# A two-layer encoder: transposed input, first products split by token tile, router logits token-major

**Trace summary.** One profiled execution on the slowest core, in us unless ns is written; L12 is line 12 of the kernel. 1 busy time (PEld: TensorE's weight loads), 2 busy tenths in 40 slices (PEclk: granted clock), 3 DMA queues, 4 the chain that ended last, 5 costly groups with the idle time before them and its releaser, 6 DMA issues.

```text
span 1889.3 us, 63648 instructions
## 1 busy us (share of the span) xinstructions
PE 1813.7 (96%) x29088; PEld 1607.9 (85%) x29088; DVE 732.3 (39%) x1806; ACT 369.2 (20%) x858; POOL 2.9 (0%) x12
## 2 busy tenths in 40 slices
PE   7999988999999999998898999999999999999997
PEld 6887877577776888787758999999999999999996
DVE  6975745201111496754523222222322232222224
ACT  5443412101001634342111000000000000000000
POOL 0000000000000000000000000000000000000000
PEclk9999999999999999999999999999999999999999
DMA  7323222524444323221366999999999999999992
GB/s 293 125 95 112 90 69 96 205 100 148 152 160 162 106 98 112 103 98 55 126 256 244 408 400 404 413 406 405 400 413 403 407 406 409 405 402 405 412 404 108
DMA packets 55081, 473.03 MB, mean 250 GB/s; under 512 B 5264, under 2 KB 5552, under 8 KB 20944
## 3 DMA queue, kind: packets, MB, share of 16 engines
q1 hardware_dynamic: 37744, 292.04, 39.9%
q10 hardware_dynamic: 16880, 177.18, 23.1%
q0 software_dynamic: 368, 2.64, 0.3%
HBM read 470.77 MB, written 1.06 MB: 250 GB/s over the span
## 4 chain that ended last, share of the span: by engine, by line
PE 91%; DVE 4%; issue 2%; ACT 2%; DMA 1%; SPq 0%; DVEq 0%; ACTq 0%
PE bank L1052 29%; PE bank L976 14%; PE bank L812 10%; PE bank L485 8%; PE bank L864 8%; PE bank L886 4%; PE bank L826 3%; PE bank L844 3%; PE bank L646 2%; PE bank L1003 1%; PE bank L1042 1%; PE bank L625 1%; DMA ring<-in_w_in 1%; PE bank L635 1%; PE bank L597 1%
## 5 line engine op out<-in xcount | busy, mean ns | idle before, releaser
L1052 PE MATMUL bank<-arena,ring 128*64 128x88 f32 x8192 | 334.6, 240 | 0.0
L1052 PEld LDWEIGHTS bank<-arena,ring 128*64 128x64 f32 x8192 | 321.4, 137 | 0.0
L1998 DVE TENSOR_TENSOR arena<-arena,bank 128x88 f32<-128x88 f32 x224 | 55.0, 246 | 548.2 <-ACT arena L1342 548.2
L1342 ACT ACTIVATE arena<-bank 128x88 f32<-128x88 f32 (+1 forms) x246 | 63.0, 256 | 935.7 <-PE bank L1052 742.0
L1052 PE MATMUL bank<-arena 128*64 128x88 f32 x6144 | 245.2, 239 | 0.6 <-DVE arena L2041 0.6
L1052 PEld LDWEIGHTS bank<-arena 128*64 128x64 f32 x6144 | 236.9, 137 | 1.5 <-issue 0.8
L812 PE MATMUL bank<-xT,ring 128*128 128x256 f32 x1024 | 227.6, 381 | 0.0
L812 PEld LDWEIGHTS bank<-xT,ring 128*128 128x128 f32 x1024 | 192.8, 190 | 30.0 <-issue 4.4
L976 PE MATMUL bank<-arena,ring 128*64 128x88 f32 x4096 | 178.1, 239 | 2.8 <-issue 2.8
L976 PEld LDWEIGHTS bank<-arena,ring 128*64 128x64 f32 x4096 | 167.3, 137 | 7.3 <-issue 3.0
L485 PE MATMUL bank<-xT,ring 128*128 128x256 f32 x736 | 165.5, 387 | 3.3 <-DMA ring<-in_w_in 2.5
(11 more groups left out here) (401 smaller groups left out, 1497.7 us busy)
## 6 DMA issues: line engine op xcount, KB each, us to landing
ring<-in_moe SPq DMA_DIRECT2D x66, 1536.0 KB, 9.6
ring<-in_moe ACTq DMA_DIRECT2D x62, 1536.0 KB, 10.0
arena<-in_moe SPq DMA_DIRECT2D x49, 1536.0 KB, 9.8
arena<-in_moe ACTq DMA_DIRECT2D x47, 1536.0 KB, 9.4
ring<-in_ffn SPq DMA_DIRECT2D x22, 1536.0 KB, 6.4
ring<-in_w_gate SPq DMA_DIRECT2D x32, 1024.0 KB, 5.0
ring<-in_w_in SPq DMA_DIRECT2D x14, 1536.0 KB, 6.5
ring<-in_w_branch SPq DMA_DIRECT2D x8, 1024.0 KB, 4.9
```

The costliest lines, as they stand in the source:

```text
L1052: last = mm(bank[c:c + STRIP, g * CAP:(g + 1) * CAP], w[:, at:at + STRIP], rhs[:, kt, :], start=(kt == 0), stop=(kt == KT - 1), skip_group ...
L1342: f(ff_sl[:, i % 2, 0:n], bank[:, 0:n], ACT.Silu).then_inc(S["h_silu"], 1)
L1998: tt_(ACTIVE_H[:, i, :], ff_sl[:, s % 2, 0:CAP], bank[:, CAP:2 * CAP], ALU.mult)\
```

**Old kernel.**

| | before |
|---|---|
| time, median of 3 runs | 1892.32 us (1888.81 to 1892.98) |
| the profiled execution, its own time | 1891.1 us |
| its span in the profile | 1889.3 us |
| TensorE busy, share of the span | 1813.7 us, 96% |
| VectorE busy | 732.3 us, 39% |
| ScalarE busy | 369.2 us, 20% |
| chain of waits that ended last | PE 91%, DVE 4%, issue 2%, ACT 2%, DMA 1% |

**Task.**

```python
for l in range(DEPTH):
    p = x @ w_in[l] + b_in[l]
    ...
    for n in range(N_BRANCH):
        merged = merged + jax.nn.sigmoid(x @ w_gate[l, n] + b_gate[l, n]) * (branches[n] @ w_branch[l, n])
    x = layer_norm(ALPHA * x + merged @ w_out[l], ln1_g[l], ln1_b[l])
    if l % 2 == 0:
        ff = swiglu(x, ffn_w1[l // 2], ffn_w3[l // 2], ffn_w2[l // 2])
    else:
        ff = moe_swiglu(x, moe_router[l // 2], moe_w1[l // 2], moe_w3[l // 2], moe_w2[l // 2])
    x = layer_norm(ALPHA * x + ff, ln2_g[l], ln2_b[l])

def moe_swiglu(x, router, w1, w3, w2):
    logits = (t @ router).astype(jnp.float32)
    top_val, top_idx = lax.top_k(logits, TOP_K)
    probs = jax.nn.softmax(top_val, axis=-1)
    combine = jnp.sum(jax.nn.one_hot(top_idx, N_EXPERTS, dtype=jnp.float32) * probs[..., None], axis=1)
    for e in range(N_EXPERTS):
        out = out + combine[:, e:e + 1] * swiglu(t, w1[e], w3[e], w2[e])
```

**Patch.** The input is handed over transposed and loaded straight to `xT` in two halves of the width, each ahead of one tile of the first weight unit; the first transposes and their copies are gone. The constants are reordered, so that a small early part is loaded first and the rest after the first copy of projection results. At the norms the first consumer is split by token tile: half of the first tile's products stand between the transposes of the two tiles, the rest behind them; ScalarE copies the first tile to `xT` before it takes the second tile's root. The router's products have the tokens as stationary operand, so that logits come out token-major; the choice of experts is made ahead of the weights, and the weights after the number of passes. Some PSUM banks are renumbered.

```diff
+        def wait_xT(eng, call, tt, kt):
+
+            if kt % 4 == 0 and not tt:
+                eng.wait_ge(S["xT_ready"], 4 * (call - 1) + kt // 4 + 1)
+            elif kt % 2 == 0 and tt:
+                name, value = ("xT_ready", 4 * (call - 1) + 3) if kt < 4 else ("xT_ready_dve", 2 * (call - 1) + 1)
+                eng.wait_ge(S[name], value + kt % 4 // 2)
 
...
+            def transposed_x(call, ready, beside):
+
                 for tt in range(TT):
                     for hf in range(2):
                         ready(tt, hf)
                         if tt and hf:
-                            b = open_bank(("xT", call, tt, hf), "xT_ready_dve", 2 * call + 2)
+                            b = open_bank(("xT", call, tt, hf), "xT_ready_dve", 2 * call)
                         else:
-                            b = open_bank(("xT", call, tt, hf), "xT_ready", 4 * call + (4 if tt else hf + 1) - 2)
+                            b = open_bank(("xT", call, tt, hf), "xT_ready", 4 * (call - 1) + (4 if tt else hf + 1))
                         for k in range(4):
                             last = nc.tensor.transpose(b[:, k * P:(k + 1) * P],
                                                        x_tok[:, tt, (4 * hf + k) * P:(4 * hf + k + 1) * P], ident)
-                        fill(last)
+                        fill(last, ("xT", call, tt, hf))
+                    if tt == 0:
+                        beside(0, range(0, 4))
+                beside(0, range(4, KT))
+                beside(1, range(KT))
+
+            def project_first(tt, kts):
+
+                w = unit_wait(pe, ("in", 1, 0))
+                if tt == 0 and kts[0] == 0:
+                    open_bank(("in", 1, 0), "p_ready", bank=6)
+                for kt in kts:
+                    wait_xT(pe, 2, tt, kt)
+                    for j in range(2):
+                        last = mm(banks[6][:, j * T + tt * P:j * T + (tt + 1) * P], w[:, j, kt * P:(kt + 1) * P],
+                                  xT[:, kt, tt * P:(tt + 1) * P], start=(tt == kt == j == 0), stop=(kt == KT - 1),
+                                  skip_group_check=True)
+                if tt:
+                    fill(last, ("in", 1, 0))
+                    unit_ends(("in", 1, 0), "bank_filled")
+
+            def hidden_first(tt, kts):
+
+                u0 = first_ff[0]
+                for i in range(2):
+                    if tt == 0 and kts[0] == 0:
+                        pe.wait_ge(slot_loaded[i], 16 * slot_uses(u0 + i))
+                    for g in range(2):
+                        for kt in kts:
+                            if i == g == 0:
+                                wait_xT(pe, 1, tt, kt)
+                            last = mm(banks[6 + i][:, g * T + tt * P:g * T + (tt + 1) * P],
+                                      ring[:, i, (g * KT + kt) * P:(g * KT + kt + 1) * P],
+                                      xT[:, kt, tt * P:(tt + 1) * P], start=(tt == kt == g == 0), stop=(kt == KT - 1),
+                                      skip_group_check=True)
+                    if tt:
+                        last.then_inc(S["h_filled"], 1)
+
+            def route_first(tt, kts):
+
+                if tt == 0 and kts[0] == 0:
+                    open_bank(("logits",), "dve_freed", bank=6)
+                for kt in kts:
+                    wait_xT(pe, 3, tt, kt)
+                    last = mm(banks[6][:, tt * NE:(tt + 1) * NE], xT[:, kt, tt * P:(tt + 1) * P], M("router", kt * NE, NE),
+                              start=(tt == kt == 0), stop=(kt == KT - 1), skip_group_check=True)
+                if tt:
+                    fill(last, ("logits",))
...
-                j = 0
-                for k, (j0, n) in enumerate(IN_UNITS):
-                    w = unit_wait(pe, ("in", L, k))
+                j = 2 * L
+                for k, (j0, n) in list(enumerate(IN_UNITS))[L:]:
+                    if j:
+                        w = unit_wait(pe, ("in", L, k))
+                    else:
+                        pe.wait_ge(S["w0_loaded"], 16)
+                        w = stream[units["in", L, k]][2]
                     for i in range(n):
+                        if j == 1:
+                            unit_wait(pe, ("in", L, k))
                         if j % 2 == 0:
                             b = open_bank(("in", L, j // 2), "p_ready")
                         for kt in range(KT):
-                            if j == 0 and kt % 2 == 0:
-                                wait_xT(pe, 2 * L, kt // 2)
+                            if j == 0 and kt % 4 == 0:
+                                pe.wait_ge(S[("x_lo_loaded", "x_hi_loaded")[kt // 4]], 16)
...
-                b = open_bank(("route",), "ro_logits")
-                for kt in range(KT):
-                    if kt % 2 == 0:
-                        wait_xT(pe, 3, kt // 2)
-                    last = mm(b[0:NE, 0:T], M("router", kt * NE, NE), xT[:, kt, :], start=(kt == 0), stop=(kt == KT - 1))
-                fill(last)
-                pe.wait_ge(S["ro_logits"], 1)
-                b = open_bank(("logits",), "dve_freed")
-                for tt in range(TT):
-                    last = nc.tensor.transpose(b[:, tt * NE:(tt + 1) * NE], logitsT[0:NE, tt * P:(tt + 1) * P],
-                                               ident[0:NE, 0:NE])
-                fill(last)
                 all_banks_free()
                 for k in range(4):
-                    residual(banks[4 + k], k // 2, k % 2, False).then_inc(S["z_filled"], 1)
+                    residual(banks[2 + k], k // 2, k % 2, False).then_inc(S["z_filled"], 1)
 
                 pe.wait_ge(S["ro_done"], 1)
-                b = open_bank(("rank",), "dve_freed")
+                b = open_bank(("rank",), "dve_freed", bank=7)
...
+                    if k == L == 0:
+                        act.dma_start(cst[:, EARLY:NCO], A["cst"][:, EARLY:NCO]).then_inc(S["cst_loaded"], 16)
...
+                    if tt and k < 3:
+                        read_xT(k + 1, 0)
                     act.wait_ge(S["ln_sum"], TT * k + tt + 1)
                     step(f(ln_rstd[:, tt:tt + 1], ln_mv[:, tt, 1:2], ACT.Sqrt,
                            bias=C("eps", 5, 1) if scale == 0.5 else EPSL), "ln_sd", hold=False)
+                if k < 3:
+                    read_xT(k + 1, 1)
...
-            act.dma_start(cst[:, 0:P], A["cst"][:, 0:P]).then_inc(S["ident_loaded"], 16)
             act.dma_start(pv[:, :], A["pv"][0]).then_inc(S["pv_loaded"], 16)
-            act.wait_ge(S["x_loaded"], 32)
-            act.dma_start(cst[:, P:NCO], A["cst"][:, P:NCO]).then_inc(S["cst_loaded"], 16)
+            act.dma_start(cst[:, 0:EARLY], A["cst"][:, 0:EARLY]).then_inc(S["early_loaded"], 16)
+            act.wait_ge(S["x_hi_loaded"], 16)
             act.dma_start(pm[:, :], A["pm"][0]).then_inc(S["pm_loaded"], 16)
-            read_xT(0)
             act.wait_ge(S["pv_loaded"], 16)
             s5_tables(0, 0)
-            act.wait_ge(S["cst_loaded"], 16)
+            act.wait_ge(S["early_loaded"], 16)
...
-                b = bank_of(dve, ("route",))
                 R = lambda k: ro[:, k, :]
                 w2_ = lambda a: a.rearrange("p (t e) -> p t e", t=2)
-                step(cp(logitsT[0:NE, :], b[0:NE, 0:T]), "ro_logits", hold=False)
                 b = bank_of(dve, ("logits",))
                 step(cp(R(1), b[:, 0:16]), "dve_freed")
                 for tt in range(TT):
...
                     step(nc.vector.max_index(ro_idx[:, tt, :], R(2)[:, tt * 8:tt * 8 + 8], l))
                 step(cp(R(3), ro_idx[:, :, :].rearrange("p a b -> p (a b)")))
                 m, ix = w2_(R(2)), w2_(R(3))
+                e8 = bc(C("e8"), 1, 2)
+                tt_(w2_(R(6)), e8, bc(ix[:, :, 0], 2, NE), ALU.is_equal)
+                step(tt_(w2_(R(7)), e8, bc(ix[:, :, 1], 2, NE), ALU.is_equal))
+                step(tt_(R(0), R(6), R(7), ALU.add), "ro_done")
                 step(tt_(R(4)[:, 0:2], m[:, :, 1], m[:, :, 0], ALU.subtract), "ro_diff")
+                cp(choice9[:, :, 0:NE], w2_(R(0)))
+                cp(choice9[:, :, NE:NE + 1], w2_(R(0))[:, :, 0:1])
                 dve.wait_ge(S["ro_exp"], 1)
                 step(ts(R(5)[:, 0:2], R(4)[:, 0:2], 1.0, None, ALU.add))
                 step(nc.vector.reciprocal(R(5)[:, 0:2], R(5)[:, 0:2]))
                 step(tt_(R(5)[:, 2:4], R(4)[:, 0:2], R(5)[:, 0:2], ALU.mult))
-                e8 = bc(C("e8"), 1, 2)
-                step(tt_(w2_(R(6)), e8, bc(ix[:, :, 0], 2, NE), ALU.is_equal))
-                step(tt_(w2_(R(7)), e8, bc(ix[:, :, 1], 2, NE), ALU.is_equal))
-                step(tt_(w2_(R(8)), w2_(R(6)), bc(R(5)[:, 0:2], 2, NE), ALU.mult))
-                step(tt_(w2_(R(9)), w2_(R(7)), bc(R(5)[:, 2:4], 2, NE), ALU.mult))
-                step(tt_(R(8), R(8), R(9), ALU.add))
-                step(tt_(R(0), R(6), R(7), ALU.add), "ro_done")
-                for dst, src in ((choice9, R(0)), (weight9, R(8))):
```

(81 more changed lines are left out.)

1 line of the change is left out of this document (removed).

**Forecast.** The prediction took TensorE to set the time almost everywhere, so the gain was its standstill at the start and three norms. Terms 4.0 + 3.0 + 1.0 + 2.3 = 10.3 us gave 1882.0 us, range 1878.0 to 1887.0.

**Outcome.** The edit hardly moved the run time (-0.34%).

| | before | changed |
|---|---|---|
| median | 1891.49 us (1888.81 to 1892.98, 6 runs) | 1884.67 us (1880.16 to 1886.62, 6 runs) |
| ratio to before | | 0.9966, 95% interval 0.9955 to 0.9977 |
| profiled execution | 1891.1 us | 1880.16 us |
| its span | 1889.3 us | 1878.4 us |

The changed kernel is 0.34% faster, 6.8 us by the medians. Measured a second time it gave 0.9951 (0.9936 to 0.9965). The profiled execution was the fastest of its six; its mean granted clock was 0.992, and that of the slowest (1886.62 us) 0.987. What the code does is the same in both, so part of a difference between two single traces is the clock, and a stage has to be read with the clock beside it.

What follows compares the result with a forecast made beforehand.

Steps and rivals of the forecast that it cites:

- First norm, 3.0 us forecast: At the first norm, first-tile products fill TensorE's wait for the second tile, at about the same work; end 3.0 us earlier.
- Second norm, 1.0 us forecast: At the second norm only one unit is split, and a quarter of it overlaps with the delay: 1.0 us gained.
- Start, 4.0 us forecast: At the start, 1.9 MB come later, so the second weight unit lands near 16.5 us, not 20.48: 4.0 us earlier.
- Router, 2.3 us gain forecast: At the router, narrow products beside the copies give logits 3.2 us earlier; less 0.9 us for weights, net 2.3 us.
- The 0.9 us counted for the weights on VectorE's path: Before the first expert, weights once hidden under the residual now stand on VectorE's path, costing 0.9 us.
- The rival, that 128-column products are paced by the mean weight load of 0.19 us: Dense stage loses 7 us, projection 4 us, against 6.3 us gained elsewhere: 1897 us; chance of slower 0.03.

**Why the prediction held in its sum and missed in its parts.**

The forecast was 1882.0 us, 10.3 us faster than the 1892.32 us known then, from four terms: 4.0 us at the start, 3.0 at the first norm, 1.0 at the second, 2.3 at the router. Measured was 1884.67 us, 0.9966 of the time before, inside the range of 1878.0 to 1887.0. The main cause of the gain is the split of the first products at the first two norms: with the start changed and the router as before, it took the kernel from 1888.73 to 1881.68 us, 7.0 us. The start alone gave 1.9 us (0.9990, interval 0.9981 to 0.9998), and the router's new form takes 29.2 to 29.4 us where the old one took 27.0 us in three traces and 28.3 us in a fourth. The split works in two ways: TensorE waits 3.2 us less at the two norms (1.7 and 1.5 us, from the traces of the kernel before and of the one with the norms alone changed), and less of its work there runs at half clock (a granted clock of 0.50, the 1.2 GHz level), 1.6 and 2.7 us less busy time in the same two traces. The norms alone ran at 0.9938 (0.9925 to 0.9951) of the time before, but with a mean clock of 0.994 against 0.989 beside them, which can make up to 10 of its 11.0 us; so that time is not what the overlap is worth. That the sum came within its range is in part luck: the second norm gave more than its term, and the router lost where it should have gained.

- **First norm, 3.0 us forecast: mechanism right, size right only for a trace with a clock loss in it.** The first tile's products fill the wait for the second tile's root, and 128 columns take half the time of 256, as forecast. The stage took 25.97 to 25.99 us in six traces with the split. Unsplit it took 29.28 us in the trace before, with a granted clock of 0.94, and 27.60 us in another with 1.00. So overlap is worth 1.6 us, and the other 1.7 us of the first comparison was half clock. The forecast took the old work from a row that had run partly at 0.50 (64 records, two to a product, in 15.72 us, 0.246 us each and not 0.217) and the new work at full clock.
- **Second norm, 1.0 us forecast: mis-sized.** The stage took 25.72 and 25.27 us unsplit, at clocks of 0.87 and 0.86, and 21.54, 21.55, 21.55, 21.84, 21.95 and 23.36 us split, at 1.00 in three traces and 0.85 to 0.92 in the others. The gain is 1.9 to 4.2 us. The forecast counted only the idle time that is filled, which is 1.5 us of the 4.2 (4.54 us idle before, 3.03 us with the norms alone split); the other 2.7 us are work that no longer ran at half clock. Here the transposes and their waits were followed by half clock in both unsplit traces, and with products between them the clock held in half of the split ones.
- **Start, 4.0 us forecast: the wrong wait was taken for the limit.** The forecast let the landing of the second weight unit set the end. It no longer comes too late; TensorE runs the first four weight tiles without a gap, so its own first products set the end. They begin at 8.11 us, not near 6: from 3 to 6 us the transfers moved 257 GB/s, against 398 before. Why the early transfers are slower wasn't tried. The row then takes 17.07 us, and not the 13.9 us that 64 records of 0.217 us would: the first 14 take 0.43 us each, as at half clock. In the kernel before, the slow time at the start fell on the 16 transposes (0.23 us each, against 0.13 us at the third norm) and on only 6 records of the products (2.40 us). What comes off at the start is 2.5 us in this pair and 2.5 to 3.5 us in six traces with the new start, against 31.11 us in the trace before; in the other trace with the old start it ended at 32.43 us.
- **What the start gives back wasn't foreseen.** Layer 0's mixers, the same code in all, took 332.69 us in both traces with the old start and 334.35 to 337.64 us in six with the new one: one stretch at a clock of 0.50 with the old start, two to four with the new one. That is 1.7 to 5.0 us, the size of what the start gains, and it fits the 1.9 us measured for the start alone. With the norms split and the old router, the old start ran at 0.9938 of the time before at a mean clock of 0.994, the new one at 0.9956 (0.9943 to 0.9970) at 0.990. This points to the new start, but the intervals overlap and the two ran on different chips; the cause stays open.
- **Router, 2.3 us gain forecast: 2.2 us loss in the pair of traces.** The step that failed is that the narrow products would run at their full speed. They have 8 columns, and they follow 4 us in which TensorE worked 1.25 us. The granted clock then was 0.50 from 970 to 980 us and, in a second trace, from 972 to 982 us: 24 of the 32 router records took 0.21 us and not 0.13, the residual behind them 0.17 us and not 0.12, so the logits came no sooner and the rank later. With dense filler products among them (512 columns, the result unused) the clock stayed at 1.00 and the stage took 26.32 us, filler and all, against 29.22 and 29.35 us without filler and 27.04 us in the old form. So half clock is the cause, as far as one trace with filler shows. Two of the fillers, 1.7 us, stood between the last transposes and the logits; a stage at full clock without them would take about 24.6 us, an estimate from these rows, 2.4 us less than the old form's 27.0 us. But the old form ran at a clock of 0.94; at full clock it would take about 25.4 us (27.04 x 0.94, an estimate), so the new shape itself is worth some 0.8 us. The 0.9 us counted for the weights on VectorE's path cost 0.5 us (6.10 us from the rank's copy to the first expert product, before 5.58).
- **The rival, that 128-column products are paced by the mean weight load of 0.19 us, didn't come:** they took 0.113 to 0.119 us a record at full clock. Its loss of 7 us in the dense stage was low by its own figures: 128 x 0.19 us is 24.3 us, 8.6 us more than the old row's 15.72.

The Trainium skill's page "TensorE: Matmul & The Clock Gate" says in Part 1, "What's actually happening", that the throttled state is the default and that activity releases it. The traces agree in part: the clock stood at 0.50 behind waits and 8-column products, and at 1.00 with dense filler in the same places; but it also stood at 0.50 while TensorE was shown busy for 6.00 of 6.00 us.

How often the clock falls elsewhere in a run goes with the spread of the times: the changed kernel took 1880.16 us with a mean clock of 0.992 and 1886.62 us with 0.987.

**What to carry to other kernels.**

A norm between two products is a good place to split the next product by token tile: the work was the same (24.7 us busy at full clock), and at both norms the wait shrank; the half clock behind it was gone in all six traces at the first norm and in three of six at the second. Before taking a difference from a trace's row, read the granted clock of that stretch: a row that ran at 0.50 promises a gain that the next run may not have lost. And a product made narrow to save time may cost it: here PE was shown busy at half clock with eight columns on full weights (0.21 us a record and not 0.13), and the dense work behind them paid as well (0.17 us and not 0.12).

**What the runs showed that was not expected.**

- Useful work moved between the narrow products made the stage longer: with half of the residual placed between the router's products, the clock stayed at 0.50 for 20 us and the stage took 31.90 us, against 29.22 us with all of it behind them. Why this work didn't hold the clock where the filler did wasn't tried further.
- Added work made a stage shorter, and by more than was expected of it: 26.32 us with five filler products at the router, 29.22 us without.
- PE's busy share says nothing of this: in the changed kernel's router it is 6.00 us of 6.00 at a clock of 0.50 from 970 to 976 us. Nor does the clock column at the very start: it reads 1.00 there while the first 14 records take 0.43 us each, twice as long as the later ones.
